# A quarter of the w1/w3 low parts on GpSimd, and masked score columns left out

**Profile.** The page is one execution under the profiler, slowest core; times in us unless marked ns, Lnnn a source line. Parts: engine busy times, 40 slices in busy tenths (PEclk is TensorE's granted clock), DMA queues, the critical chain, the costliest instruction groups (busy, mean ns, idle before and its releaser), DMA issues. The chain is left out here.

```text
span 2727.0 us, 37343 instructions
## 1 busy us (share of the span) xinstructions
PE 2547.0 (93%) x11986; PEld 2061.1 (76%) x11986; DVE 1464.3 (54%) x1861; ACT 1031.0 (38%) x1404; POOL 977.5 (36%) x564
## 2 busy tenths in 40 slices
PE   7999999999999999979999997999799859999995
PEld 5888877888888888857777775888588747777874
DVE  6379964443000000047777775775344388888894
ACT  6234321211111111126666663000121237888884
POOL 2212221221111122138777775434033224444443
PEclk9999999999999999979999998999899969999998
DMA  6233322111222222143333335776554259898883
GB/s 193 72 99 114 112 85 66 35 55 53 69 73 69 73 69 76 59 107 93 103 88 89 104 99 179 200 216 181 161 185 154 108 219 340 308 295 270 296 285 80
DMA packets 240176, 377.27 MB, mean 138 GB/s; under 512 B 23488, under 2 KB 140224, under 8 KB 231904
## 3 DMA queue, kind: packets, MB, share of 16 engines
q1 hardware_dynamic: 223168, 331.13, 37.1%
q0 software_dynamic: 13536, 41.96, 6.1%
q10 hardware_dynamic: 3392, 3.15, 0.6%
HBM read 315.15 MB, written 112.39 MB: 157 GB/s over the span
## 5 line engine op out<-in xcount | busy, mean ns | idle before, releaser
L363 PE MATMUL p_main<-hT_hi,p_w_hi 128*128 128x512 f32 x1504 | 595.4, 396 | 0.0
L363 PE MATMUL p_main<-hT_hi,p_w_lo 128*128 128x512 f32 x1504 | 585.9, 390 | 0.0
L363 PE MATMUL p_main<-hT_lo,p_w_hi 128*128 128x512 f32 x1504 | 585.5, 389 | 0.0
L98 POOL TENSOR_TENSOR p_w_hi<-p_w_raw,ones_col 128x1024 fp32r<-128x1024 f32 x49 | 95.0, 1939 | 895.7 <-PE p_main L363 702.1
L1045 POOL TENSOR_TENSOR at_p_lo<-at_probs,at_p_hi 128x1024 fp32r<-128x1024 f32 (+1 forms) x160 | 348.0, 2188 | 102.4 <-ACT at_probs L1236 96.0
L363 PEld LDWEIGHTS p_main<-hT_hi,p_w_hi 128*128 128x128 f32 x1504 | 282.4, 188 | 61.1 <-issue 3.9
L363 PEld LDWEIGHTS p_main<-hT_lo,p_w_hi 128*128 128x128 f32 x1504 | 282.5, 188 | 60.8 <-issue 3.8
L363 PEld LDWEIGHTS p_main<-hT_hi,p_w_lo 128*128 128x128 f32 x1504 | 282.4, 188 | 59.4
L918 DVE COPY p_gate_bias_now<-p_gate_bias 128x1 f32 (+1 forms) x24 | 3.6, 153 | 470.4 <-ACT p_arena L688 470.4
L1289 DVE TENSOR_REDUCE at_least<-at_a 128x1 f32<-128x512 f32 (+2 forms) x320 | 180.7, 602 | 114.4 <-PE at_a L1142 94.0
L2432 DVE TENSOR_TENSOR ex_in_lo<-ex_raw_in,ex_in_hi 128x1024 fp32r<-128x1024 f32 x184 | 216.7, 1220 | 46.5 <-ACT ex_in_hi L2361 46.2
(11 more groups left out here) (320 smaller groups left out, 4937.5 us busy)
## 6 DMA issues: line engine op xcount, KB each, us to landing
ex_raw_in<-in_w_dram SPq DMA_DIRECT2D x92, 1024.0 KB
ex_raw_out<-in_w_dram SPq DMA_DIRECT2D x46, 1024.0 KB
p_w_raw<-in_w_in_dram SPq DMA_DIRECT2D x49, 512.0 KB, 4.6
branch_gates<-p_arena SPq DMA_DIRECT2D x96, 256.0 KB, 2.1
me_gate<-branch_gates SPq DMA_DIRECT2D x32, 768.0 KB, 7.4
me_y_lo<-branch_out SPq DMA_DIRECT2D x12, 1024.0 KB, 10.5
me_w_raw<-in_w_branch_dram SPq DMA_DIRECT2D x16, 768.0 KB, 9.9
p_arena<-in_x_dram SPq DMA_DIRECT2D x16, 512.0 KB, 3.7
```

The source lines that it names most:

```text
L98: pool.tensor_tensor(hi[:, :, :], raw[:, :, :], ones_col[:, 0:1, None].broadcast_to([P, KD, P]), ALU.mult).then_inc(weights["split_hi"], 1)
L363: m = nc.tensor.matmul(main[c][:, :], w[b][:, k, :], h[:, k, cols], start=(n == 0), stop=(n == 3 * KD - 1))
```

**Old kernel.**

| | us |
|---|---|
| median of three runs | 2739.05 |
| the profiled execution, its own time | 2728.88 |
| its span in the trace | 2727.0 |
| TensorE busy | 2547.0 (93%) |
| VectorE busy | 1464.3 (54%) |
| ScalarE busy | 1031.0 (38%) |
| GpSimd busy | 977.5 (36%) |
| TensorE busy in 1500 to 1600 us (attention) | 97.99 of 100 |
| TensorE / VectorE / ScalarE / GpSimd busy in 2380 to 2440 us (experts) | 56.12 / 52.58 / 50.52 / 28.45 of 60 |
| DMA engines' share in that stretch | 0.88 |

**Computes.**

```python
# attention, in blocks of 128 queries
s = einsum('bhqd,bhkd->bhqk', qb, kb) * scale + c[q] - c[k]
s = where(mask, s, -inf)              # a query sees no later key
p = softmax(s);  y = p @ v
# experts: blocks of token rows that share one expert e
yb = (silu(xb @ w1[e]) * (xb @ w3[e])) @ w2[e]
out = segment_sum(yb * slot_gate, slot_tok)
```

**Modification.** In attention, from the third step on, the second 128 keys of a diagonal step are multiplied with 128 query columns fewer, those that the mask covers whole, and the mask's product shrinks from 256 to 128 columns. In the experts, from block 2 on, the fourth quarter of the low part of w1 and w3 is made by GpSimd, after its scatter of an earlier block, under a semaphore of its own (`in_last`), on which TensorE and the reload of the raw weights wait. Blocks 0 and 1 stay with VectorE.

```diff
--- before.py
+++ after.py
@@ -1166,13 +1166,16 @@
                 left = 2 * P if kt == 4 * c + 2 else 0
                 diag = kt >= 4 * c
                 for u in range(2):
+
+
+                    first = left + (u * P if diag and t >= 2 else 0)
                     keys = slice((kt + u) * P, (kt + u + 1) * P)
-                    queries = slice(c * CH + left, (c + 1) * CH)
-                    nc.tensor.matmul(st_ps[t % 2][:, u, left:CH], k_a[b][0:KA, keys], q_a[b][0:KA, queries], start=True, stop=False)
-                    m = nc.tensor.matmul(st_ps[t % 2][:, u, left:CH], k_b[b][:, keys], q_b[b][:, queries], start=False, stop=not diag)
+                    queries = slice(c * CH + first, (c + 1) * CH)
+                    nc.tensor.matmul(st_ps[t % 2][:, u, first:CH], k_a[b][0:KA, keys], q_a[b][0:KA, queries], start=True, stop=False)
+                    m = nc.tensor.matmul(st_ps[t % 2][:, u, first:CH], k_b[b][:, keys], q_b[b][:, queries], start=False, stop=not diag)
                     if diag:
-                        reach = (u + 1) * P
-                        m = nc.tensor.matmul(st_ps[t % 2][:, u, left:left + reach], ident_r[:, :], wide[:, 2 * P - reach:2 * P], start=False, stop=True)
+                        reach = (u + 1) * P - (first - left)
+                        m = nc.tensor.matmul(st_ps[t % 2][:, u, first:first + reach], ident_r[:, :], wide[:, 2 * P - reach:2 * P], start=False, stop=True)
                 m.then_inc(scored, 1)
 
             def weigh(t):
@@ -2195,7 +2198,7 @@
         fetched = [sem(f"fetched{b}") for b in range(2)]
         stored = [sem(f"stored{b}") for b in range(2)]
         fetch_set, put_set, may_move = sem("fetch_set"), sem("put_set"), sem("may_move")
-        in_high, in_low, out_high, out_low = sem("in_high"), sem("in_low"), sem("out_high"), sem("out_low")
+        in_high, in_low, in_last, out_high, out_low = sem("in_high"), sem("in_low"), sem("in_last"), sem("out_high"), sem("out_low")
         x_turned, x_high, x_low = sem("x_turned"), sem("x_high"), sem("x_low")
         inner_done, silu_done, inner_set, i_turned, i_high, i_low = (sem("inner_done"), sem("silu_done"), sem("inner_set"),
                                                                      sem("i_turned"), sem("i_high"), sem("i_low"))
@@ -2204,6 +2207,7 @@
         LOADS = 3 * 16
         PIECES = 4
         KP = KD // PIECES
+        EARLY = KD - KP
 
         def wait_pair(eng, sems, b, u, each):
 
@@ -2227,7 +2231,8 @@
         def _(sp):
             def load(b, u):
                 through = b * (LOADS // 2) - LOADS // 2 * u
-                load_expert(sp, weights, w1, w3, w2, plan, b, u, (w_loaded[u], through), (in_low, b * KD - 2 * KD), (out_low, b - 2))
+                sp.wait_ge(in_last, b - 2)
+                load_expert(sp, weights, w1, w3, w2, plan, b, u, (w_loaded[u], through), (in_low, b * EARLY - 2 * EARLY), (out_low, b - 2))
 
 
             pairs = pairs_of(sp)
@@ -2260,17 +2265,27 @@
                 pool.indirect_dma_start(scratch["sum"], bass.IndirectOffsetOnAxis(ap=put[u][:, :], axis=0), y[u][:, :], None,
                                         bounds_check=S - 1, oob_is_err=False, compute_op=ALU.add).then_inc(stored[u], 16)
 
+            def last_piece(b, u):
+                r = buffer_of(pool, b)
+                k = slice(EARLY, KD)
+                pool.wait_ge(in_high, b * PIECES + PIECES)
+                pool.tensor_tensor(in_lo[u][:, k, :].rearrange("p k (h n) -> p k h n", h=2), raw_piece(r, k),
+                                   in_hi[u][:, k, :].rearrange("p k (h n) -> p k h n", h=2), ALU.subtract).then_inc(in_last, 1)
+
             pairs = pairs_of(pool)
             for b in range(5):
                 fetch_rows(b, b % 2)
             fetch_rows(5, 1)
+            last_piece(2, 0)
             store_rows(0, 0)
+            last_piece(3, 1)
             with pool.Fori(1, BLOCKS // 2) as i:
                 with pool.If(i < pairs - 1):
                     for u in (0, 1):
                         b = i * 2 + u
                         fetch_rows(b + 4, u)
                         store_rows(b - 1, 1 - u)
+                        last_piece(b + 2, u)
                 with pool.If(i == pairs - 1):
                     b = i * 2
                     store_rows(b - 1, 1)
@@ -2298,8 +2313,10 @@
                     pe.wait_ge(inner_set, b - 1)
                 n = 0
                 for k in range(KD):
-                    if k % KP == 0:
-                        pe.wait_ge(in_low, b * KD + (k + KP))
+                    if k == EARLY:
+                        pe.wait_ge(in_last, b + 1)
+                    elif k % KP == 0:
+                        pe.wait_ge(in_low, b * EARLY + (k + KP))
                     for xs, ws in ((xT_hi, in_hi), (xT_hi, in_lo), (xT_lo, in_hi)):
                         m = nc.tensor.matmul(h_ps[u][:, :], xs[u][:, k, :], ws[u][:, k, :], start=(n == 0), stop=(n == 3 * KD - 1))
                         n += 1
@@ -2431,7 +2448,7 @@
                     dve.wait_ge(in_high, b * PIECES + (p + 1))
                     dve.tensor_tensor(in_lo[u][:, k, :].rearrange("p k (h n) -> p k h n", h=2), raw_piece(r, k),
                                       in_hi[u][:, k, :].rearrange("p k (h n) -> p k h n", h=2),
-                                      ALU.subtract).then_inc(in_low, KP)
+                                      ALU.subtract).then_inc(in_last if p == PIECES - 1 else in_low, 1 if p == PIECES - 1 else KP)
 
             def out_low_part(b, u):
                 r = buffer_of(dve, b)
@@ -2460,7 +2477,7 @@
                     in_low_part(b + 2, u, (0,))
                 i_low_part(b, u)
                 if ahead:
-                    in_low_part(b + 2, u, range(1, PIECES))
+                    in_low_part(b + 2, u, range(1, PIECES - 1))
                 if out_ahead:
                     out_low_part(b + 1, 1 - u)
```

**After the run.** Slower: a run takes 0.9% more time than it did.

| | before | after |
|---|---|---|
| median, us | 2739.68 (2731.41 to 2740.71, 4 runs) | 2760.88 (2756.95 to 2762.93, 4 runs) |
| the profiled execution, its own time | 2728.88 | 2756.95 |
| its span | 2727.0 | 2755.1 |
| first to last exponent of attention | 437.4 | 432.7 |
| first to last `ex_ps_h<-ex_in_hi` product of the experts | 461.0 | 491.9 |

The medians differ by 21 us. The ratio is 1.009, 95% interval 1.0075 to 1.0105, which is 25 us; both say slower. Attention is 4.7 us shorter in the trace and the experts are 30.9 us longer, of a span that grew by 28.1 us. (One execution, of 3695.71 us at a granted clock of 0.649, of the kernel in the last experiment, is not in its ratio.)

The account below looks back on a forecast made before the run. The prediction took TensorE as nearly the limit (busy 98% of attention, 95% of experts) and summed 2739.05 - 3.7 (attention) + 6 (VectorE held off) - 1 (relief) to about 2740.5 us, 2724 to 2763 us in 8 of 10 cases.

Parts of the forecast that it names:

- forecast of no change: Whole kernel: about 2740.5 us against 2739.05 before; within 0.3% was given a chance of 0.42.
- Attention, 3.7 us shorter: Attention's trimmed half-steps: only the 31 of 62 at 512 columns pay, twice 0.06 us each, -3.7 us.
- GpSimd and VectorE exclude each other: Experts: a VectorE operation on two SBUF tensors ends only after GpSimd's subtraction, which needs 2.40 us.
- Where GpSimd's subtraction falls: Experts: starts when VectorE's third quarter ends; low part of w2 and gated inner product come about 1.1 us later.
- The relief of VectorE is worth at most 1 us: Experts: VectorE's freed 1.22 us per block precedes an operation waiting for ScalarE; perhaps 1 us of late weights is won.
- The experts' net loss, 6 us less 1: Experts: 0.1 to 0.2 us lost in each of 44 blocks, +6 us, less 1 us won from VectorE's lateness.
- The strongest way to a slower end, 2762 us: Experts: GpSimd's chain per block grows from about 6 to 9 us, delaying stores and weight buffers; kernel takes 2762 us.
- The slip of 0.5 us per block: Experts: stores and the freeing of weight buffers come 0.5 us later per block if GpSimd's chain nears the block's period.
- A slower end of any kind: Whole kernel: slower by over 0.3%, chance 0.32.

Follow-up runs that it names:

- the last experiment: Against the kernel with GpSimd's additional subtraction and shorter score products: TensorE's last quarter of the first product also waits for that subtraction; 2740.6 us, ratio 1.0015.

**Why the forecast of no change missed.**

The main cause of the 21 us is that GpSimd makes its quarter late and that others now wait for it, above all the next load of w1 and w3. Three raw buffers feed the experts, and a buffer is free only when its last low part is made. GpSimd's subtraction takes 3.0 us on top of its scatter and gather, and it came to each quarter only after the high part had long been ready (no idle time in front of the 44). 40 of the 41 loads that follow such a quarter go out 2.5 to 2.8 us after its end. The load of w1 and w3 therefore goes out 3.4 us ahead of that of w2 instead of 6.7. The experts take 491.9 us in the trace where they took 461.0 (467.9 in a second trace of the same expert code).

Kernels that differ in one thing each separate this, as ratios to the kernel before, all with the shorter score products:

- 0.9995: nothing of the experts' change.
- 0.9975: both new waits, of the load and of TensorE, for a bare signal of GpSimd's without work. The waits alone cost nothing.
- 1.0014: an additional subtraction on GpSimd, nobody waiting for it. 5 us.
- 1.0047: the same, and the load waits for it. 9 us more, the largest part that a run isolates.
- 1.0015: the same subtraction, and only TensorE waits for it. Nothing more.
- 1.009: the changed kernel, with the quarter itself and both waits. Another 12 us, which stay open.

How much a late load can cost was also measured without GpSimd: with nobody making the fourth quarter, a load let go 7.0 us ahead of w2's gave 2734.7 us and one let go 1.1 us ahead gave 2778.6 us. By estimate up to 22 of these 44 us are a lower granted clock (0.94 against 0.99), which the changed kernel (0.98) doesn't have.

Point by point:

- **Attention, 3.7 us shorter: right in size, not visible at the end.** The prediction took 0.06 us from each of 62 products of 512 columns and nothing from those of 256, because products of 128 columns already cost more than their columns. In the changed kernel's trace attention is 4.7 us shorter (437.4 to 432.7 us from the first to the last exponent), in the trace of the trimmed products alone 2.7 us; in all nine traces with the trimmed products it takes 432.7 to 436.0 us. Timed alone, that kernel has a ratio of 0.9995 (0.9982 to 1.0008): a gain of this size is inside the interval.
- **GpSimd and VectorE exclude each other: right.** It was read from a VectorE operation of 3.92 us that ended 2.02 us after GpSimd's; the shortest of its kind took 2.05 us. After the change a quarter of VectorE's took 4.38 us and ended 1.09 us after GpSimd's, and the mean of all rose from 1220 to 1859 ns. By the Trainium skill, SBUF — State Buffer, "SBUF: two separate sides", the two engines share a pair of ports under an exclusive lock, and a VectorE operation with two SBUF inputs takes it too, against a GpSimd operation that reads SBUF. That the one that comes second blocks fully and doesn't merely slow down agrees with these rows. The page has the operation that starts first keep the lock. Here VectorE's record starts 0.30 us ahead of GpSimd's and VectorE still had to wait; starts on GpSimd are rough in this profile, so the rows don't settle who came first.
- **Where GpSimd's subtraction falls: wrong.** The prediction had it start when VectorE's third quarter ends and push back the low part of w2, and with it the gated inner product, by about 1.1 us. In the rows shown it starts 4.7 us after that end, and the first quarter of the next block is held up instead: 2.81 us on average over the 44, before 1.22. The low part of w2 went from 2296 to 2345 ns only. The subtraction was put at 2.40 us and took 3.02 on average. The path as described exists when the quarter is made ahead of the scatter: there the low part of w2 took 3252 ns and TensorE waited 39.3 us for the gated product, in the changed kernel 19.4, before 12.2.
- **The relief of VectorE is worth at most 1 us: consistent with the runs.** Its freed 1.2 us stood before an operation that waits for ScalarE. With the quarter left out and the loads in time the ratio is 0.9995, the same as with VectorE making all four, each within about 3 us.
- **The experts' net loss, 6 us less 1: the step that failed.** The measured loss of the experts' change is 26 us. The prediction's 6 us were for VectorE held off by GpSimd, and an additional subtraction with nobody waiting for it does cost 5 us, though that run holds VectorE up less (39 us in all) than the changed kernel (89 us). Left out of the sum, put at nothing, was what now waits for GpSimd: 9 us for the load of w1 and w3 alone, and up to 12 us more where both waits and the quarter itself come together.
- **The strongest way to a slower end, 2762 us: right in time, partly by luck.** It named GpSimd's chain growing from 6 to 9 us and the freeing of weight buffers slipping. In the stretch shown GpSimd takes 8.8 us from scatter to scatter without waiting for a DMA, and the buffers came free late. It also named the stores, which were not late in this kernel: ScalarE waited 3.5 us for them, 11.2 before. The slip of 0.5 us per block, which gave the 2762, came from no row. A slower end of any kind got 0.32 of the chances; the two lines of the diff that put waits on the load and on TensorE were in the prediction's hands, and the lateness should have been costed as a term of the sum.

Not settled: the last 12 us, for which TensorE's wait in company with late weights and the harder exclusion are both left; how much ScalarE's waits for weights cost, as the kernel with the bare signal waited 54.9 us for them and was the fastest; and why that kernel, with VectorE making all quarters, has a ratio of 0.9975, lower than the trimmed products alone.

**What to carry to other kernels.**

When work moves to another engine, list everything that waits for its result, and ask for each when it is needed: a product two blocks later may have time, while the release of an input buffer starts a transfer, here in a stage where the DMA engines are busy 88% of the time. An engine that looks half idle (GpSimd 28.45 of 60 us) may be a chain of waits with little room: add up its chain from one pass to the next, without the DMA waits, and compare that with the stage's period (here 8.8 us of 10.7, which is 491.9 us over 46 blocks). Ask also at which point of the pass it gets to the moved work, since that decides whom it holds up. And before moving work off an engine, ask what the operation behind it waits for: here that was a third engine, and the relief brought nothing that could be measured.

**What the runs showed of the hardware that was not expected.**

- The exclusion can cost the other engine more than the length of the operation that holds it off. VectorE's quarter at 2521.31 took 4.38 us for 1.22 us of work, so it was held for about 3.2 us, while the record of GpSimd's subtraction is 2.99 us long (2521.61 to 2524.60) and overlaps the end of a scatter issue (to 2522.16). Which of the two held VectorE in the first 0.3 us the records don't say. Issues of scatters alone did not hold it up: before the change all 184 quarters took 1.21 to 1.27 us.
- Where the same kind of subtraction stands in GpSimd's order decides what it holds up: behind the scatter VectorE's quarters (mean 1859 ns, low part of w2 2345), ahead of it the low part of w2 (3252 ns, quarters 1276).
- Less work can be slower: the kernel without the fourth quarter, with nothing in its place, took 2778.6 us against 2733.9 with it; with the wait on its load changed it took 2734.7.
- TensorE's rate of products of few columns in attention, after the change (timeline, start us, us):

```profile
1508.76 0.22 PE L1178 MATMUL at_st<-at_wide,at_ident_r 128*128 128x128 f32 x1
1508.82 0.39 PE L1174 MATMUL at_st<-at_q_a,at_k_a 97*128 97x384 f32 x1
1509.05 0.34 PE L1175 MATMUL at_st<-at_q_b,at_k_b 128*128 128x384 f32 x1
1509.22 0.22 PE L1178 MATMUL at_st<-at_wide,at_ident_r 128*128 128x128 f32 x1
```

The product of 128 columns is followed by the next after 0.06 us, but the product of 384 columns behind it takes 0.23 us to its successor, where the second one of 384 takes 0.17. What the short product seems to save, the one behind it gives back.
